# First output projection: the h1 transposes follow two products later, with a third bf16 copy buffer

## The diff under test

`OT` of slot m-2, in place of m-1, follows product m, on TensorE and on VectorE. The bf16 copies have three buffers in place of two; the third lies in memory that the sample states' stores read, so ScalarE waits for those four stores at m = 2. Slots 8 and 9 of the last block are both transposed behind the first K/V product.

```diff
@@ buffers
         onesf = A.alloc([128, 128], F32)
+        h1b.append(A.alloc([128, 512], BF16))
@@ TensorE
             def OT(blk, slot, T):
-                bi = (blk * 10 + slot) % 2
+                bi = (blk * 10 + slot) % 3
                 e.wait_ge(*at("h1b", blk, slot))
@@
-                    if blk or slot:
-                        pb, ps = divmod(blk * 10 + slot - 1, 10)
+                    if blk * 10 + slot >= 2:
+                        pb, ps = divmod(blk * 10 + slot - 2, 10)
                         OT(pb, ps, slotT(ps))
@@ TensorE, K/V products
                 if slot == 0:
+                    OT(3, 8, 128)
                     OT(3, 9, 32)
@@ ScalarE
-                    if m >= 2:
-                        e.wait_ge(*at("htr", *divmod(m - 2, 10)))
-                    act(h1b[m % 2][:T, :], h1p[m % 6][:T, :], AF.Copy).then_inc(*done("h1b", blk, slot))
+                    if m == 2:
+                        for q in range(4):
+                            e.wait_ge(*at(f"sS{q}", "out", 3))
+                    if m >= 3:
+                        e.wait_ge(*at("htr", *divmod(m - 3, 10)))
+                    act(h1b[m % 3][:T, :], h1p[m % 6][:T, :], AF.Copy).then_inc(*done("h1b", blk, slot))
@@ VectorE
-                    if m:
-                        pb, ps = divmod(m - 1, 10)
+                    if m >= 2:
+                        pb, ps = divmod(m - 2, 10)
                         OT(pb, ps, slotT(ps))
@@
             norm2(9)
+            OT(3, 8, 128)
             OT(3, 9, 32)
```

## The program it belongs to

```python
def gla_layer(h, ...):
    ...
    o = o.reshape(B, L, GLA_VALUE_DIM).astype(h.dtype) * jax.nn.silu(r)
    return h + o @ w_out, S.astype(s0.dtype)        # h1 = x + o @ w_out_a

def trunk(...):
    ...
    kv = rmsnorm(h, g_norm_kv) @ w_kv               # reads h1
    ...
    h = swa_layer(h, k, v, ...)                     # rmsnorm(h, g_norm_b) @ w_in_b reads h1 too
```

## Where the time went without the edit

| what | us |
|---|---|
| profiled execution, its own time | 1280.63 |
| its span in the trace (slowest core) | 1279.1 |
| spans of the 8 cores | 1274.1 to 1279.1 |
| three timed runs: lowest, median, highest | 1280.41, 1411.34, 1487.42 |
| TensorE matmul busy (share of the span) | 1211.4 (95%) |
| VectorE busy | 579.9 (45%) |
| ScalarE busy | 558.1 (44%) |
| share of TensorE in the chain that ended last | 88% |

### Its profile

The page is one execution under the profiler, slowest core; times in us unless marked ns, Lnnn a source line. Parts: engine busy times, 40 slices in busy tenths (PEclk is TensorE's granted clock), DMA queues, the critical chain, the costliest instruction groups (busy, mean ns, idle before and its releaser), DMA issues.

```text
span 1279.1 us, 23649 instructions; the slowest of 8 cores (1274.1 to 1279.1 us)
## 1 busy us (share of the span) xinstructions
PE 1211.4 (95%) x8471; PEld 657.1 (51%) x8550; DVE 579.9 (45%) x975; ACT 558.1 (44%) x1143; POOL 93.6 (7%) x126
## 2 busy tenths in 40 slices
PE   2899999999999999999999999999999999999995
PEld 2565675554454455445544444456655555554442
DVE  4464442135414622561366455532256555666236
ACT  6465433245516530752353334422146464766222
POOL 0000010000000100010001111101000000000001
PEclk9999999999999999999999999999999999999998
DMA  9968684442844474575439998646545555435869
GB/s 253 197 135 162 133 109 98 63 59 80 146 67 66 122 132 60 94 160 80 54 99 186 193 196 175 145 66 122 75 60 87 71 67 94 67 61 127 153 138 297
DMA packets 110776, 151.89 MB, mean 119 GB/s; under 512 B 5448, under 2 KB 84872, under 8 KB 108440
## 3 DMA queue, kind: packets, MB, share of 16 engines
q0 software_dynamic: 84016, 88.65, 45.3%
q1 hardware_dynamic: 26360, 61.60, 16.8%
q10 hardware_dynamic: 288, 0.14, 0.0%
HBM read 193.58 MB, written 29.10 MB: 174 GB/s over the span
## 4 chain that ended last, share of the span: by engine, by line
PE 88%; ACT 4%; issue 3%; DMA 3%; DVE 1%; DVEq 0%; SPq 0%; ACTq 0%; POOL 0%; POOLq 0%
PE ps L345 28%; PE ps L703 17%; PE ps L521 9%; PE ps L648 6%; PE ps L408 4%; ACT arena L798 3%; PE ps L440 3%; PE ps L452 2%; PE ps L358 2%; PE ps L346 2%; PE ps L668 2%; DMA sb_wbuf<-w_in_a 2%; PE ps L743 1%; PE ps L716 1%; DMA arena<-xw 1%
## 5 line engine op out<-in xcount | busy, mean ns | idle before, releaser
L1122 DVE TENSOR_TENSOR arena<-ps,arena 128x512 f32<-128x512 f32 (+8 forms) x344 | 194.6, 569 | 463.9 <-PE ps L522 151.1
L345 PE MATMUL ps<-sb_wbuf,arena 128*128 128x512 bf16 x1658 | 381.2, 379 | 4.0 <-issue 1.9
L798 ACT ACTIVATE arena<-arena 128x512 bf16<-128x512 f32 (+9 forms) x363 | 263.7, 750 | 273.2 <-DVE arena L1122 208.3
L798 ACT ACTIVATE arena<-ps 128x512 bf16<-128x512 f32 (+9 forms) x343 | 176.3, 553 | 337.1 <-PE ps L346 102.6
L345 PEld LDWEIGHTS ps<-sb_wbuf,arena 128*128 128x128 bf16 (+1 forms) x1710 | 163.4, 98 | 199.1 <-issue 10.5
L703 PE MATMUL ps<-arena,sb_wbuf 128*128 128x384 bf16 (+1 forms) x1440 | 231.7, 315 | 0.0
L703 PEld LDWEIGHTS ps<-arena,sb_wbuf 128*128 128x128 bf16 x1440 | 138.9, 98 | 83.7 <-issue 13.3
L521 PE MATMUL ps<-arena,sb_wbuf 128*128 128x384 bf16 (+1 forms) x720 | 128.1, 331 | 0.0
L1122 DVE TENSOR_TENSOR arena<-ps,sb_gvec 128x512 bf16<-128x512 bf16 (+4 forms) x142 | 104.9, 777 | 50.1 <-PE ps L359 33.7
L1122 DVE TENSOR_TENSOR arena<-arena 128x1024 bf16<-128x1024 bf16 (+3 forms) x120 | 72.9, 613 | 59.7 <-ACT arena L798 55.0
L648 PE MATMUL ps<-sb_wbuf,arena 128*128 128x512 bf16 x416 | 96.8, 379 | 1.0 <-issue 0.2
(11 more groups left out here) (117 smaller groups left out, 848.5 us busy)
## 6 DMA issues: line engine op xcount, KB each, us to landing
sb_wbuf<-w_in_a POOLq DMA_DIRECT2D x26, 1024.0 KB, 18.1
arena<-xw SPq DMA_DIRECT2D x16, 1024.0 KB, 10.6
sb_wbuf<-w_in_b POOLq DMA_DIRECT2D x16, 1024.0 KB, 16.2
arena<-xw SPq DMA_DIRECT2D x36, 256.0 KB, 7.6
sb_wbuf<-w_in_a POOLq DMA_DIRECT2D x16, 512.0 KB, 21.5
arena<-st_in SPq DMA_DIRECT2D x16, 512.0 KB, 13.6
ssamp<-arena SPq DMA_DIRECT2D x16, 512.0 KB, 2.8
sb_wbuf<-w_out_a POOLq DMA_DIRECT2D x8, 1024.0 KB, 19.9
```

The costliest lines, as they stand in the source:

```text
L345: e.matmul(psum[b][:T, 0:nco], lhsT=xTt[:, k, c0:c0 + T], rhs=wt[:, k, wc:wc + nco], start=k == 0, stop=False)
L798: return e.activation(out=out, in_=in_, func=func, **kw)
L1122: return e.tensor_tensor(out=out, in0=in0, in1=in1, op=op)
```

## Timing with the edit

Run time stayed within half a per cent, down by 0.39%.

The change makes the kernel faster by 0.4%: the ratio to the kernel before is 0.9961, with a 95% interval of 0.995 to 0.9972. On the 1281.85 us that the kernel before takes undisturbed on that chip, this is 5.0 us, with an interval of 3.6 to 6.4 us. The median after the change is 1276.9 us undisturbed (1277.61 us over all ten runs, against 1282.45 us before), and the profiled execution took 1277.04 us with a span of 1275.5 us. (In some executions of either kernel the cores of one die run at a lower granted clock and take up to about 205 us longer; the median of 1411.34 us shown ahead of the change is such an execution, and the ratio and the undisturbed times leave them out.)

The account below looks back on a forecast made before the run. The prediction took TensorE to set the pace where the change acts, with 7.1 us in five waits for ScalarE's copy to win: 1280.6 - 7.1 = 1273.5 us, predicted as 1274 us, range 1269 to 1281 us.

Parts of the forecast that it names:

- TensorE sets the pace and its 7.1 us of waits for ScalarE are what can be won: Where the change acts, TensorE is busy nearly throughout; its five waits for ScalarE's bf16 copy, 7.1 us, should all go.
- a full product covers the copy and only five places matter: A 128-row product covers add and copy; waits arise only at four block ends (1.42 us at slot 9) and first transpose.
- the third buffer's wait for the sample stores costs nothing: ScalarE's wait for the sample stores before using the third copy buffer should end before ScalarE reaches it.
- the start of the K/V projection absorbs one more eviction pair: VectorE's added 1.29 us eviction pair ahead of the 0.74 us scaling fits in 2.1 us before the first transposed keys.
- the way to a slower kernel, a wait in each of ten K/V slots: Added 1.29 us recurs as TensorE's wait at ten K/V slots, 13 us, giving 1286.4 us; slower by over 2%: 0.03.
- the end moves by the sum of the five waits, 7.1 us: TensorE is on the chain that ends last, so the kernel's end moves from 1280.6 to 1273.5 us.
- the start of the sum: The 1280.6 us for the kernel before, from which the forecast subtracted 7.1 us of waits.

## Review

### Why the prediction was right about the waits and too large in its sum

The main cause of the measured gain is where the transposes stand in TensorE's order at the ends of the blocks. Before the change TensorE transposed slot 8 behind the product of slot 9, which has 32 rows and takes 1.08 us; ScalarE's copy of slot 8 was not there yet, and TensorE stood still for 1.4 us, four times. With nothing else changed than that slots 8 and 9 are transposed behind the next block's first product, the stage from the first output product to the next layer fell from 188.9 us to 183.3 us (means, the latter of seven of eight cores). That is 5.6 us, the four waits. The fifth, 1.6 us at the stage's first transposes, went when block 0 was shifted as well.

Point by point:

- That TensorE sets the pace and its 7.1 us of waits for ScalarE are what can be won: right. After the change those waits are gone. The Trainium skill, in "Perfetto Trace Analysis", section "Optimization Strategy", advises to look for the gaps on the engine that limits, to find what releases each, and to make that start sooner. This trace agrees as to the gaps: matmul busy time was 95% of the span before and after, and the waits told what was to be won. What removed them here was not an earlier copy but a later place for the work that reads it.
- That a full product covers the copy and only five places matter: right. Shifting block 0 and the block ends alone took the stage from 188.9 us to 181.7 to 182.4 us, about 7 us, no less than shifting every slot did.
- That the third buffer's wait for the sample stores costs nothing: right, and the buffer brings nothing either. Alone it gave a ratio of 1.0005 (0.9995 to 1.0015), and the whole shift on two buffers had the stage of the change, 182.5 to 182.8 us. In one slot of that shift on two buffers the transposes that read a buffer ended at 696.9 us, and ScalarE began to write it again at 698.3 us.
- That the start of the K/V projection absorbs one more eviction pair: right, with less room than the prediction read. It counted the 2.1 us from the end of VectorE's scaling to the first transposed keys as room; two copies of the keys stand in between, so the room was 1.47 us, and after the change 0.48 us of it is left. TensorE did not wait, and the way to a slower kernel, a wait in each of ten K/V slots, did not come about.
- The step that failed is that the end moves by the sum of the five waits, 7.1 us. The stage gave 6.3 us and the kernel 5.0 us (3.6 to 6.4). Of the difference 0.8 to 0.9 us is a new wait: in block 2 (the third of the four) the transposes of slots 6 and 7 and those of a key tile take turns in two PSUM banks, and slot 7's, now behind the short product, had to wait 0.89 us until VectorE had evicted slot 6. The prediction looked at whether the copy was ready there and not at whether the bank was free. In the kernel that shifts only block 0 and the block ends that wait does not arise, and its stage is 0.8 us shorter than the change's.
- The time predicted, 1274 us, was 3 us under the 1277 us measured, and inside its range of 1269 to 1281 us. About 2 us of that is the gain taken too large. The rest is the start of the sum: 1280.6 us was one execution of the kernel before, and its undisturbed median is 1281.85 us.

The time also gained less than the stage, and in the kernel that moves only the block ends the traces show where: 5.6 us in the stage, 3.1 us in the time (1.9 to 4.3). Behind the stage, in the second attention layer, TensorE stops for 2.2 us in every kernel. In this one the granted clock fell behind that stop on all eight cores, to a mean of 0.66 over the next 5 us, which loses about 1.7 us (an estimate, 5 * 0.34). The kernel that also issues the stores of h1 from ScalarE's queue has the same fall on all eight cores and gained 4.1 us (2.6 to 5.8). The runs that were not traced bear it out. Over all runs behind the ratios, the mean granted clock of all cores was 0.9918 and 0.9920 in these two kernels, against 0.9932 and 0.9933 in the kernel before on the same chips; 0.0013 of 1275 us is 1.7 us. The kernel that shifts block 0 and the block ends had the fall on no core, a mean clock of 0.9931, and gained 5.8 us (3.8 to 7.8) of its 7 us. No run shows why the clock falls behind this stop in some kernels and not in others.

What stays open is the change's own last 1.3 us, from the stage's 6.3 to the time's 5.0. It lies within the interval. In its profiled execution the clock fell behind that stop on two cores of eight, neither of them the slowest, and on one of eight before. A late store of h1 cost one core 2.3 us in the stage, behind a VectorE wait of 6.3 us for it, but that core too was not the slowest. The slowest, core 6, entered the stage last, at 677.7 us, where the others entered between 670.7 and 675.0 us and the cores of the kernel before between 670.4 and 674.3 us. Its granted clock was 0.95 in the first 100 us, against 1.00 on the core that entered first, and that lies ahead of all that the change touches. One profiled execution of each kernel does not show how often this happens.

### What to carry to other kernels

In a loop that runs dependent work one tile behind, look at the ragged tile: the delay that a full tile covers is bare behind a short one, and moving the dependent work at that tile alone can win most of what deepening the pipeline everywhere wins, here 5.6 of 6.3 us in the stage. Before adding a buffer, ask when the old one is read and when it is written again; here two were enough. After reordering, check every resource that the moved work takes, the PSUM banks too, and not only the data that it waits for. And measure the stage beside the whole: a gain in one stage can be lost in part to the clock in a later one.

### What the runs showed of the hardware

A short stop of TensorE can cost more than itself, and its length alone does not decide whether it does. The 2.2 us stop in the second attention layer is on all 64 profiled cores, with a granted clock of 1.00 in the 8 us up to its end. On 21 of them the clock then fell to a mean of 0.66 over the next 5 us; on the other 43 it stayed at 1.00. On one of the 21 the clock was 0.50 within those 5 us, the lower of its two levels (1.2 of 2.4 GHz), and fifteen matmuls took 4.29 us, where a core at 1.00 took 2.61 us for them. The 21 are all 16 cores of the two kernels that move the block ends only, two of eight with the change, two of eight with the whole shift on two buffers, and one of eight before. So a change in one stage was followed by another clock some 280 us later, in code that it does not touch.

Inside the stage, core 0 of the kernel that moves only the block ends stood still for 2.24 us in block 1, and from 1.4 us behind that stop the granted clock was 0.50 for 3 us; twelve matmuls took 4.24 us in place of 2.75. With the change core 7 stood still for 1.65 and, 1.5 us later, for 0.42 us at about the same place, and its granted clock stayed at 1.00.

A store that shares GpSimd's queue with weight loads can be late by some microseconds on one core and not on the next. VectorE waited 2.0 to 6.3 us for such a store on 14 of the 48 cores profiled with that queue, 13 of them among the 32 cores whose transposes had been moved, and on none of the 16 with the stores on ScalarE's queue. From issue to landing the slowest store of a core took 14.8 to 25.2 us on the first queue and 10.0 to 13.2 us on the second. Which part of that is the queue and which the engine that issues the store was not separated, and the kernel before took the same time either way (1.0001).
